# Late weights and normalisation rows loaded in a 120-row and an 8-row part, small loads issued earlier

## The chip, the cores and the metric

One core of a Trainium2 chip runs the whole program. The metric is device time of one execution in microseconds (us), as the median of repeated runs. The core has the engines TensorE (PE), VectorE (DVE), ScalarE (ACT), GpSimd (POOL) and SyncE (SP), and 16 DMA engines that they share. SP and ACT issue DMAs through hardware queues (q1 and q10 in the profile), POOL through a software queue (q0); q8 and q14 carry instructions.

## The reference, cut to what matters

One step of a one-layer decoder for a prompt of 256 rows and a sample of 8 rows, 1024 wide, in float32. After attention, the matrix memory and the output projection come

```
x   = layer_norm(ALPHA * x + g1 * mixed, ln1_g, ln1_b)
h2  = standardize(x) * (1 + sc2) + sh2
qry = h2 @ w_query                       # 1024 x 2048
half = qry . sub_keys ; two top-16 lists per head, their 256 sums, the best 16
idx = the 16 experts of a row and head ; g = softmax(best scores)
act = gelu(h2 . expert_u[idx])
f   = sum over 8 heads and 16 experts of (g * act) * expert_v[idx]
y   = layer_norm(ALPHA * x + g2 * f, ln2_g, ln2_b)
```

Each expert is a row of 1024 floats in the tables expert_u and expert_v, and each (row, head) picks 16 of 16384.

## The kernel before, in words

Rows go in three tiles: two of 128 prompt rows and one of the 8 sample rows. The expert part is cut into 17 units: one for each prompt tile and head, and a last one, half as long, for the sample. A unit has 16 steps (the last has 8). A step gathers 128 rows of expert_u, one to a partition (512 KB, `gather`, recorded at line 582), DVE multiplies them with h2 and sums (`dots`, line 1905), the unit's gelu and weights follow (`weights_of`), and for each step 128 rows of expert_v are gathered, which PE multiplies with the weights and sums in PSUM (`add_rows`, recorded at line 647; `add_sample` for the last unit). That is 528 gathers of 512 KB in all. POOL issues them one after the other; the two rings have 8 slots each for u and v, and POOL waits for a slot to be freed by DVE (u) or PE (v) and, at the start of a unit, for DVE's new indices (`idx_ready`, line 1876).

PE also computes the queries h2 @ w_query in four blocks of 512 columns. The first two blocks are loaded before the gathers. The other two use one place, WQ_LATE (2 MB, 128 partitions): the first is used in unit 0 and 1 (`late_queries` for c = 8 to 11), then PE signals `wq_used` (line 1109), SP loads the second, and PE waits for it before c = 12 in unit 2.

The last normalisation of a prompt tile (`finish`, line 1948) needs three tiles of 128 partitions x 1024: ln2_g, ln2_b and the prompt's g2, each one DRAM row repeated over the partitions (RA, lines 497 to 499). It runs on DVE, for tile 0 in the middle of the gathers (part 0 is the first to wait for `ln2_in`), for tile 1 behind unit 15. The sample's last normalisation (`finish_sample`) works on four quarters of 256 columns, each on 8 partitions, and needs 16 small loads of 8 rows x 256 floats: XQ from x, G2Q from the modulation rows in DRAM, LGQ and LBQ from ln2_g and ln2_b (lines 502 to 507).

The order of the loads is SP's program. Behind the second normalisation of prompt tile 1 (`h2_ready` 2, in `norm2`) SP issues the sample's modulation load (line 493), which the sample's `norm2` waits for. Behind the sample's `norm2` (`h2_ready` 3) it issues the first late weights and the three RA loads; behind `wq_used` the second late weights and then all 16 small loads. Every load is recorded at line 424, the helper `load`.

Of the kernel before, what the change touches and what calls it, by code (L numbers as in the profile page):

```python
# [32 lines left out]
P = 128  # L33
DM = 1024
KT = DM // P
SEQ = 256
NT = SEQ // P
NB = 8
# [14 lines left out]
N = 512  # L53
# [182 lines left out]
def build(nc, A, O):  # L236
    ctx = ExitStack()
    with ctx:
        made = {}

        def sems(name):
            if name not in made:
                made[name] = ctx.enter_context(nc.semaphore(name))
            return made[name]
# [14 lines left out]
        RA = sb("ra", 6144)  # L259
# [14 lines left out]
        Xv = X[:].rearrange("p (t n) -> p t n", t=3)  # L274
# [116 lines left out]
        WQ_LATE = MOD[:, DM:5 * DM]  # L391
# [29 lines left out]
        @block.sync  # L421
        def _(q):
            def load(dst, src, name):
                q.dma_start(dst, src).then_inc(sems(name), 16)

            def weights(n, w, j):
                if 4 <= n < BQ:
                    q.wait_ge(sems("blocks_used"), free_at(n))
                load(ring[:, SLOT[n], :].rearrange("p (k n) -> p k n", k=KT), w[:, :, j * N:(j + 1) * N], block_sem(n)[0])

            def ada(n, third, k):
                if n >= 4:
                    q.wait_ge(sems("blocks_used"), free_at(n))
                load(ring[:, SLOT[n], :].rearrange("p (k n) -> p k n", k=2),
                     w_ada[:, 2 * k:2 * k + 2, third * 2048:(third + 1) * 2048], block_sem(n)[0])

            load(RA[0:NB, 0:DM], A["c_sample"], "c_in")
            load(RA[NB:NB + 1, 0:DM], A["c_prompt"], "c_in")
            load(cst[:], A["consts"], "c_in")
            w_ada = A["w_ada"].rearrange("o (k p) n -> (o p) k n", p=P)  # L440
            w_in = A["w_in"].rearrange("o (k p) n -> (o p) k n", p=P)
            w_o = A["w_out"].rearrange("o (k p) n -> (o p) k n", p=P)
            for n in range(4):
                ada(n, 0, n)
            for j in range(2):
                weights(BI + j, w_in, j)


            q.wait_ge(sems("ptab_in"), 16)
            q.wait_ge(sems("blocks_used"), 4)  # L450

            def pages_in(pool, x, entries):

                rows = pool.rearrange("o g r h d -> (o g) r (h d)")
                pages = [q.value_load(ptab[0:1, e:e + 1]) for e in entries]  # L455
                if x >= 4:
                    q.wait_ge(sems("kv_used"), x - 3)
                for g, page in enumerate(pages):
                    at = (x % 4 * 4 + g) * N
                    q.dma_start(ring_t[:, 8192 + at:8192 + at + N],  # L460
                                rows[bass.ds(page, 1), :, :].rearrange("g r n -> (g r) n")).then_inc(sems(f"kv{x % 4}"), 16)

            for x in range(KQ):
                pages_in(A["cache_k"], x, [4 * x + g for g in range(4)])

            for c in range(16):
                for pg in (2 * c, 2 * c + 1):
                    pages_in(A["cache_v"], KQ + pg, [64 * (c // 8) + 16 * g + pg % 16 for g in range(4)])
                for n in {1: (13, 14, 15, 16, 17), 2: (18,)}.get(c, ()):
                    ada(n, 1 + (n - BA) // 4, (n - BA) % 4)  # L470
                if c in (8, 9):
                    weights(BO + c - 8, w_o, c - 8)
                if c == 9:
                    q.wait_ge(sems("ada_out"), 12)
                    q.dma_start(mods[:, 2 * DM:], MOD[0:NB + 1, 2 * DM:]).then_inc(sems("mods_out"), 16)
                elif c == 11:
                    q.wait_ge(sems("mods_out"), 16)
                    for v, n in enumerate((2, 4, 3)):
                        load(GV[:, v * DM:(v + 1) * DM], mods[NB:NB + 1, n * DM:(n + 1) * DM].partition_broadcast(P), "ln1_in")
                elif c == 13:  # L480
                    q.wait_ge(sems("state_T_out"), 1)
                    load(RA[:, 2 * DM:3 * DM], A["ln1_g"].partition_broadcast(P), "ln1_in")
                    load(RA[:, 3 * DM:4 * DM], A["ln1_b"].partition_broadcast(P), "ln1_in")
            w_q = A["w_query"].rearrange("o (k p) n -> (o p) k n", p=P)

            q.wait_ge(sems("kv_used"), 2 * KQ)
            load(SKN.rearrange("p (s d) -> p s d", s=2), A["sub_keys"].rearrange("o s n d -> (o n) s d"), "sk_in")
            for j in range(2):
                weights(BQ + j, w_q, j)
            q.wait_ge(sems("var_ready"), 6)  # L490
            load(MOD[0:NB, 2 * DM:3 * DM], mods[0:NB, 2 * DM:3 * DM], "ln1_in")
            q.wait_ge(sems("h2_ready"), 2)
            load(MOD[0:NB, 3 * DM:5 * DM], mods[0:NB, 3 * DM:5 * DM], "ln1_in")
            q.wait_ge(sems("h2_ready"), 3)
            q.wait_ge(sems("cs_stored"), 32)
            load(WQ_LATE.rearrange("p (k n) -> p k n", k=KT), w_q[:, :, 2 * N:3 * N], "wq_in")
            load(RA[:, 0:DM], A["ln2_g"].partition_broadcast(P), "ln2_in")
            load(RA[:, DM:2 * DM], A["ln2_b"].partition_broadcast(P), "ln2_in")
            load(RA[:, 2 * DM:3 * DM], mods[NB:NB + 1, 5 * DM:6 * DM].partition_broadcast(P), "ln2_in")
            q.wait_ge(sems("wq_used"), 1)  # L500
            load(WQ_LATE.rearrange("p (k n) -> p k n", k=KT), w_q[:, :, 3 * N:4 * N], "wq_in")
            for e in range(4):
                rows, cols = slice(32 * e, 32 * e + NB), slice(256 * e, 256 * e + 256)
                load(XQ[rows, :], Xv[0:NB, 2, cols], "ln2_in")
                load(G2Q[rows, :], mods[0:NB, 5 * DM + 256 * e:5 * DM + 256 * e + 256], "ln2_in")
                load(LGQ[rows, :], A["ln2_g"][:, cols].partition_broadcast(NB), "ln2_in")
                load(LBQ[rows, :], A["ln2_b"][:, cols].partition_broadcast(NB), "ln2_in")
            q.wait_ge(sems("y_ready"), 3)
            for e in range(2):
                load(O["y_sample"].rearrange("b o d -> (b o) d")[:, 256 * e:256 * e + 256], YQ[32 * e:32 * e + NB, :], "stored")  # L510
# [129 lines left out]
        def _(q):  # L640
# [460 lines left out]
            def late_queries(c):  # L1101

                if c % 4 == 0:
                    q.wait_ge(sems("wq_in"), 16 * (c // 4 - 1))
                q.wait_ge(sems("q_out"), c + 3)
                queries(c, bank[Q_BANK[c]], slice(0, R))
                if c == 11:
                    E.sync()
                    q.sem_inc(sems("wq_used"), 1)
# [384 lines left out]
        def _(q):  # L1494
# [453 lines left out]
            def finish(t, part):  # L1948

                g2 = RA[:, 2048:3072]  # L1950
                x, y = Xv[:, t, :], SN[:, 0:DM]
                var = mv[:, 2 * t + 1:2 * t + 2]
                if part:
                    E.after(done[t])
                if part == 0:
                    E.sync()
                    q.wait_ge(sems("ln2_in"), 48 + 256)
                    E.wait("f_ready")
                    for e in range(2):
                        E.op(v.tensor_tensor(y[:, e * N:(e + 1) * N], bank[F_BANK[t] + e][:], g2[:, e * N:(e + 1) * N], ALU.mult))  # L1960
                elif part == 1:
                    E.op(v.scalar_tensor_tensor(y, x, ALPHA, y, ALU.mult, ALU.add))
                elif part == 2:
                    for e in range(2):
                        E.op(v.bn_stats(stats[:, t * 12 + 6 * e:t * 12 + 6 * e + 6], y[:, e * N:(e + 1) * N]))
                elif part == 3:
                    step(v.bn_aggr(mv[:, 2 * t:2 * t + 2], stats[:, t * 12:t * 12 + 12].rearrange("p (e n) -> p e n", e=2)))
                    E.op(v.tensor_scalar(var, var, EPS, None, ALU.add), "var2_ready")
                elif part == 4:
                    E.op(v.scalar_tensor_tensor(y, y, mv[:, 2 * t:2 * t + 1], RA[:, 0:DM], ALU.subtract, ALU.mult))  # L1970
                elif part == 5:
                    E.wait("rstd2_ready")
                    E.op(v.scalar_tensor_tensor(x, y, rstd[:, t:t + 1], RA[:, DM:2 * DM], ALU.mult, ALU.add), "y_ready")
                done[t] = E.last
# [78 lines left out]
```

## Time and profile before

| | |
|---|---|
| median of 3 runs | 1117.96 us (1117.9 to 1118.08) |
| the profiled execution, its own time | 1116.8 us |
| its span | 1115.0 us, 1.8 us less than its time |
| busy in the span: PE, DVE, POOL, ACT | 865.3, 752.2, 627.3, 101.4 us |
| DMA | 413.21 MB, mean 371 GB/s over the span |
| chain that ended last, largest shares | DMA 42%, POOL 19%, PE 11%, DVE 10% |

The chain is the work that ended last, followed back from the last instruction. Its largest parts are gathers in flight (DMA) and their issue on POOL. Times below are from the start of the span.

### The profile page before, as it was taken

What the parts mean: (1) busy time and instruction counts of PE and PEld (TensorE: products, weight loads), DVE (VectorE), ACT (ScalarE), POOL (GpSimd) and SP (SyncE); (2) the same over time, 40 slices, a digit from 0 to 9 for tenths busy, and PEclk for the clock granted to TensorE, in tenths of its full rate; (3) what the DMA queues carried; (4) which work ended last, traced back from release to release, by engine and by line L of the source; (5) the groups of instructions that cost most, each with busy time, mean ns of one, the idle gap of its engine ahead of it and who ended that gap; (6) DMA issues with size and microseconds to landing.
All of it is one profiled execution on the core that took longest, in us unless ns stands there. A gap on an engine that the chain in (4) does not pass through costs nothing.

```text
span 1115.0 us, 10117 instructions
## 1 busy us (share of the span) xinstructions
PE 865.3 (78%) x3007; PEld 317.8 (29%) x3007; DVE 752.2 (67%) x1708; ACT 101.4 (9%) x320; POOL 627.3 (56%) x608
## 2 busy tenths in 40 slices
PE   2899994788698783987888777777777777777776
PEld 0565633344422373322232111111111111111111
DVE  2368888444575698876675867777886767776754
ACT  0111111461100120000000000000000000000000
POOL 0045557930000037777677677777677777777672
PEclk9899996688798987899999899999999999999999
DMA  9989999689999459999999999999999999999995
GB/s 323 388 265 378 387 393 390 247 337 334 341 319 366 160 206 407 395 410 406 390 408 410 409 410 408 409 410 409 410 410 410 409 409 410 409 409 410 408 404 210
DMA packets 141612, 413.21 MB, mean 371 GB/s; under 512 B 14891, under 2 KB 21968, under 8 KB 138452
## 3 DMA queue, kind: packets, MB, share of 16 engines
q0 software_dynamic: 76608, 278.97, 63.2%
q1 hardware_dynamic: 49828, 110.13, 27.3%
q10 hardware_dynamic: 15122, 23.47, 6.0%
q8 instruction: 24, 0.39, 0.1%
q14 instruction: 30, 0.25, 0.1%
HBM read 406.18 MB, written 6.37 MB: 370 GB/s over the span
## 4 chain that ended last, share of the span: by engine, by line
DMA 42%; POOL 19%; PE 11%; DVE 10%; issue 9%; SPq 6%; ACT 2%; ACTq 0%; POOLq 0%; DVEq 0%; PEldq 0%
DMA ring<-in_expert_v,vidx 17%; POOL ring L582 16%; DMA ring<-in_expert_u,idx 14%; DMA ring<-in_cache_k 7%; PE bank L647 5%; PE bank L644 4%; SPq L460 4%; DMA ring<-in_w_ada 3%; DMA ring<-in_cache_v 2%; DVE ring L1905 2%; SPq L455 2%; DVE ra L1564 1%; POOL ht L548 1%; POOL mod L546 1%; PE bank L655 1%
## 5 line engine op out<-in xcount | busy, mean ns | idle before, releaser
L647 PE MATMUL bank<-ring,mix 128*32 128x512 f32 (+1 forms) x1088 | 462.0, 605 | 128.8 <-DMA ring<-in_expert_v,vidx 120.4
L1905 DVE CUSTOM_DVE_ANT_0 ring<-ring,bank 128x1024 f32<-128x1024 f32 x256 | 311.6, 1219 | 170.1 <-DMA ring<-in_expert_u,idx 168.2
L582 POOL DMA_INDIRECT ring<-in_expert_u,idx x264 | 250.5, 949 | 106.9 <-issue 64.1
L582 POOL DMA_INDIRECT ring<-in_expert_v,vidx x256 | 243.2, 950 | 83.9 <-issue 60.8
L647 PEld LDWEIGHTS bank<-ring,mix 128*32 128x32 f32 (+1 forms) x1088 | 89.2, 110 | 466.1 <-DMA ring<-in_expert_v,vidx 287.4
L538 POOL TENSOR_TENSOR ra<-ra 128x1024 f32<-128x1024 f32 x32 | 75.0, 2346 | 85.9 <-DVE ra L1564 85.9
L526 POOL TENSOR_TENSOR small<-small 128x1 f32<-128x1 f32 (+1 forms) x9 | 6.0, 669 | 170.3 <-DVE small L1815 144.1
L644 PE MATMUL bank<-ht,ring 128*128 128x264 f32 (+2 forms) x448 | 94.6, 376 | 4.6 <-DVE w L1554 2.6
L1564 DVE TENSOR_TENSOR ra<-ring,bank 128x2048 f32<-128x2048 f32 x32 | 73.1, 2287 | 34.4 <-PE bank L644 19.6
L644 PE MATMUL bank<-ring,ht 128*128 128x512 f32 (+1 forms) x240 | 85.6, 638 | 2.6 <-ACT ht L1380 1.5
L644 PEld LDWEIGHTS bank<-ht,ring 128*128 128x128 f32 x448 | 80.6, 205 | 18.3 <-issue 4.8
L644 PEld LDWEIGHTS bank<-ring,ht 128*128 128x128 f32 (+1 forms) x240 | 32.7, 170 | 52.3 <-issue 50.8
L644 PE MATMUL bank<-ring,small 128*9 128x512 f32 x192 | 32.6, 805 | 14.8 <-DMA ring<-in_w_ada 14.4
L647 PE MATMUL bank<-ring,lt 128*8 128x512 f32 x256 | 35.1, 651 | 10.7 <-DMA ring<-in_cache_v 10.3
L1576 DVE TENSOR_REDUCE w<-ra 128x32 f32<-128x1024 f32 x32 | 38.9, 1214 | 2.6 <-POOL ra L538 1.5
L655 PE MATMUL bank<-cst,mix 128*128 128x128 f32 (+1 forms) x40 | 10.1, 349 | 34.6 <-DVE mix L1939 31.0
L644 PE MATMUL bank<-ht,mod 128*128 128x264 f32 x128 | 30.6, 393 | 0.0
L1447 ACT ACTIVATE small<-small 128x16 f32<-128x16 f32 (+1 forms) x17 | 3.7, 215 | 274.0 <-DVE small L1920 274.0
L644 PEld LDWEIGHTS bank<-ht,mod 128*128 128x128 f32 x128 | 23.7, 190 | 10.6 <-issue 7.0
L1905 DVE DVE_READ_ACCUMULATOR2_ANT small<- 128x1 f32 x264 | 21.9, 83 | 0.0
L1407 ACT ACTIVATE small<-small 128x16 f32<-128x16 f32 x17 | 5.3, 310 | 172.5 <-DVE small L1862 172.5
L655 PEld LDWEIGHTS bank<-cst,mix 128*128 128x128 f32 (+1 forms) x40 | 6.1, 175 | 50.8 <-DVE mix L1939 44.7
(334 smaller groups left out, 740.8 us busy)
## 6 DMA issues: line engine op xcount, KB each, us to landing
ring<-in_cache_k SPq DMA_DIRECT2D x128, 256.0 KB, 8.9
ring<-in_cache_v SPq DMA_DIRECT2D x128, 256.0 KB, 5.6
ring<-in_w_ada SPq DMA_DIRECT2D x10, 2048.0 KB, 10.3
ring<-in_w_in ACTq DMA_DIRECT2D x5, 2048.0 KB, 14.8
ring<-in_expert_u,idx POOLq DMA_INDIRECT x264, 13.1
ring<-in_w_in SPq DMA_DIRECT2D x2, 2048.0 KB, 20.5
ring<-in_w_ada ACTq DMA_DIRECT2D x2, 2048.0 KB, 10.8
ring<-in_w_out SPq DMA_DIRECT2D x2, 2048.0 KB, 11.9
```

The source lines that it names most:

```text
L455: pages = [q.value_load(ptab[0:1, e:e + 1]) for e in entries]
L460: q.dma_start(ring_t[:, 8192 + at:8192 + at + N], rows[bass.ds(page, 1), :, :].rearrange("g r n -> (g r) n")).then_inc(sems(f"kv{x % 4}"), 16)
L538: E.op(g.tensor_tensor(part[:, :, 0:AD // 2], part[:, :, 0:AD // 2], part[:, :, AD // 2:], ALU.add), "kp_folded")
L546: step(g.tensor_tensor(TAP[:, :, 0:SEQ - sh], QKT[:, 8:16, 0:SEQ - sh], cwv[:, :, j:j + 1].broadcast_to([P, 8, SEQ - sh]), ALU.mult))
L548: step(g.tensor_tensor(QK[:, :, sh:SEQ], QK[:, :, sh:SEQ], TAP[:, :, 0:SEQ - sh], ALU.add))
L582: nc.gpsimd.indirect_dma_start(ring_t[:, to:to + DM], None, table, bass.IndirectOffsetOnAxis(index[:, at:at + 1], 0)).then_inc(sems(f"{rin ...
L644: return nc.tensor.matmul(out, lhsT, rhs, start=start, stop=stop)
L647: return nc.tensor.matmul(out, lhsT, rhs, start=False, stop=False, skip_group_check=True)
L655: return nc.tensor.transpose(out, in_, cst[0:rows, C_EYE:C_EYE + rows])
L1564: E.op(v.tensor_tensor(KP[x % 2].rearrange("p (g n) -> p g n", g=4), pages, bank[4 + b % 2][:].unsqueeze(1).broadcast_to([P, 4, AW]), ALU. ...
L1576: E.op(v.tensor_reduce(LK[b % 2][:, x % 4 * 32:(x % 4 + 1) * 32], KP[x % 2].rearrange("p (x d) -> p x d", d=AD)[:, :, 0:AD // 2], AX, ALU. ...
L1905: E.op(v.tensor_tensor_reduce(out=u, in0=u, in1=h2, scale=1.0, scalar=0.0, op0=ALU.mult, op1=ALU.add, accum_out=w[:, k:k + 1]), "u_slot_free")
```

## The change

The two loads of WQ_LATE and the three loads of RA are each cut in two: partitions 0 to 119 in one DMA and partitions 120 to 127 in another. The twelve small loads of G2Q, LGQ and LBQ move up behind `h2_ready` 2; the four of XQ, which read the sample's x, move up behind `h2_ready` 3 and the RA loads. The counts of three semaphores follow (32 for each block of weights, 96 + 256 for the normalisation's loads). The same bytes are loaded to the same places.

```diff
             q.wait_ge(sems("h2_ready"), 2)
             load(MOD[0:NB, 3 * DM:5 * DM], mods[0:NB, 3 * DM:5 * DM], "ln1_in")
-            q.wait_ge(sems("h2_ready"), 3)
-            q.wait_ge(sems("cs_stored"), 32)
-            load(WQ_LATE.rearrange("p (k n) -> p k n", k=KT), w_q[:, :, 2 * N:3 * N], "wq_in")
-            load(RA[:, 0:DM], A["ln2_g"].partition_broadcast(P), "ln2_in")
-            load(RA[:, DM:2 * DM], A["ln2_b"].partition_broadcast(P), "ln2_in")
-            load(RA[:, 2 * DM:3 * DM], mods[NB:NB + 1, 5 * DM:6 * DM].partition_broadcast(P), "ln2_in")
-            q.wait_ge(sems("wq_used"), 1)
-            load(WQ_LATE.rearrange("p (k n) -> p k n", k=KT), w_q[:, :, 3 * N:4 * N], "wq_in")
-            for e in range(4):
-                rows, cols = slice(32 * e, 32 * e + NB), slice(256 * e, 256 * e + 256)
-                load(XQ[rows, :], Xv[0:NB, 2, cols], "ln2_in")
+            quarters = [(slice(32 * e, 32 * e + NB), slice(256 * e, 256 * e + 256)) for e in range(4)]
+            for e, (rows, cols) in enumerate(quarters):
                 load(G2Q[rows, :], mods[0:NB, 5 * DM + 256 * e:5 * DM + 256 * e + 256], "ln2_in")
                 load(LGQ[rows, :], A["ln2_g"][:, cols].partition_broadcast(NB), "ln2_in")
                 load(LBQ[rows, :], A["ln2_b"][:, cols].partition_broadcast(NB), "ln2_in")
+            q.wait_ge(sems("h2_ready"), 3)
+            q.wait_ge(sems("cs_stored"), 32)
+
+            late = WQ_LATE.rearrange("p (k n) -> p k n", k=KT)
+            parts = (slice(0, 120), slice(120, P))
+            for rows in parts:
+                load(late[rows], w_q[rows, :, 2 * N:3 * N], "wq_in")
+            for rows in parts:
+                count = rows.stop - rows.start
+                load(RA[rows, 0:DM], A["ln2_g"].partition_broadcast(count), "ln2_in")
+                load(RA[rows, DM:2 * DM], A["ln2_b"].partition_broadcast(count), "ln2_in")
+                load(RA[rows, 2 * DM:3 * DM], mods[NB:NB + 1, 5 * DM:6 * DM].partition_broadcast(count), "ln2_in")
+            for rows, cols in quarters:
+                load(XQ[rows, :], Xv[0:NB, 2, cols], "ln2_in")
+            q.wait_ge(sems("wq_used"), 1)
+            for rows in parts:
+                load(late[rows], w_q[rows, :, 3 * N:4 * N], "wq_in")
...
-                    q.wait_ge(sems("wq_in"), 16 * (c // 4 - 1))
+                    q.wait_ge(sems("wq_in"), 32 * (c // 4 - 1))
...
-                    q.wait_ge(sems("ln2_in"), 48 + 256)
+                    q.wait_ge(sems("ln2_in"), 96 + 256)
```

## Rows read from the trace of the kernel before

**Rows 1.** Windows view: stretch, its length, TensorE clock, DMA busy share, GB/s.

```profile
411.00:412.00 1.00, 1.00 0.70 102
412.00:413.00 1.00, 1.00 0.72 242
...
517.00:536.00 19.00, 0.91 1.03 402
536.00:543.00 7.00, 1.00 1.04 338
...
545.00:1094.00 549.00, 0.99 1.03 409
1094.00:1099.00 5.00, 1.00 1.02 406
1099.00:1100.00 1.00, 1.00 0.51 205
1100.00:1101.00 1.00, 1.00 0.20 82
1101.00:1107.00 6.00, 1.00 0.07 28
```

**Rows 2.** Timeline of PE at the end of the span.

```profile
1087.03 12.13 PE L647 MATMUL bank<-ring,mix 128*32 128x512 f32 x36 [0.66 <-DMA ring<-in_expert_v,vidx]
...
1107.27 0.62 PE L647 MATMUL bank<-ring,mix 128*8 128x256 f32 x8 [0.62 <-DMA ring<-in_expert_v,idx]
```

**Rows 3.** Timeline of POOL: the last gather issued.

```profile
1094.28 0.94 POOL L582 DMA_INDIRECT ring<-in_expert_v,idx  x1 [0.31 <-issue]
```

**Rows 4.** DMA view of 420 to 517, 700 to 800: us to landing of gathers.

```profile
ring<-in_expert_u,idx POOLq DMA_INDIRECT x43, 6.7
...
ring<-in_expert_u,idx POOLq DMA_INDIRECT x40, 14.1
```

**Rows 5.** DMA view of 545 to 1094: instruction queues, packets, MB, share of 16 engines.

```profile
q8 instruction: 8, 0.13, 0.1%
q14 instruction: 12, 0.10, 0.0%
```

**Rows 6.** DMA view of 518 to 535: SP's queue, packets, MB, share of 16 engines.

```profile
q1 hardware_dynamic: 1012, 2.07, 32.0%
```

**Rows 7.** DMA view of 385 to 398: all packets, and SP's queue.

```profile
DMA packets 17, 0.08 MB, mean 6 GB/s; under 512 B 8, under 2 KB 8, under 8 KB 8
...
q1 hardware_dynamic: 16, 0.07, 1.4%
...
mod<-mods SPq DMA_DIRECT2D x1, 64.0 KB
```

**Rows 8.** Timeline of SP's issues.

```profile
378.63 7.37 SPq L424 DMA_DIRECT2D mod<-mods  x2
399.80 0.40 SPq L424 DMA_DIRECT2D mod<-in_w_query  x1
...
516.99 0.38 SPq L424 DMA_DIRECT2D mod<-in_w_query  x1
...
518.21 0.47 SPq L424 DMA_DIRECT2D sn<-mods  x1
518.72 0.30 SPq L424 DMA_DIRECT2D sn<-in_ln_g  x1
519.07 0.30 SPq L424 DMA_DIRECT2D sn<-in_ln_b  x1
519.41 0.66 SPq L424 DMA_DIRECT2D sn<-x  x1
```

**Rows 9.** Timeline of DVE: the sample's second normalisation starts.

```profile
388.54 1.27 DVE L1805 TENSOR_TENSOR mix<-bank,mod 8x512 f32<-8x512 f32 x2 [2.85 <-DMA mod<-mods]
```

**Rows 10.** DMA view of 517 to 540: the second late weights, us to landing.

```profile
mod<-in_w_query SPq DMA_DIRECT2D x1, 2048.0 KB, 19.7
```

**Rows 11.** Timeline of PE: the first use of the second late weights.

```profile
539.06 3.83 PE L644 MATMUL bank<-ht,mod 128*128 128x264 f32 x16
```

## The prediction

> **What bounds the kernel now.** I read the stretches first. From 411 us to the end the kernel gathers experts, and from 545 to 1094 the 16 DMA engines move 409 GB/s at a busy share of 1.03 [rows 1]: they are full, and no other engine's work is the limit there. Then the end: the rate falls from 406 to 205 GB/s in 1099 to 1100, to 82 in the next microsecond, and stays at 28 from 1101 to 1107 [rows 1]. One engine of 16 moves 409 / 16 = 25.6 GB/s. So three engines still work at 1100.5, and **one engine alone** works for the last 6 us. PE waits for that engine: its last step starts at 1107.27 behind a gather [rows 2], although that gather was issued at 1094.28 [rows 3], 13 us before. The kernel ends when its slowest DMA engine ends, some 6 us after the second slowest.
>
> How did one engine fall behind, if each gather gives every engine the same? The time from issue to landing is 6.7 us before 517 and 14.1 us in 700 to 800 [rows 4]; part of this is queue that the second late weights leave, part is the lag. What is not spread evenly are the instruction packets: 8 and 12 packets with 0.23 MB from 545 to 1094 [rows 5]. If one engine carried them all, it would lose 0.23 MB / 25.6 GB/s = 9 us; the lag seen is of that size. I read it as one engine that also serves instructions.
>
> **The change, part by part.** (1) The second late weights, 2 MB in the full stretch. In 518 to 535 SP's queue moves 2.07 MB and takes 32.0% of 17 us on each engine, 5.4 us [rows 6]; for the whole 2.10 MB that is 5.5 us of every engine. A load of 8 rows shows how few rows are spread: in 385 to 398 a load of 64 KB (8 rows of 8 KB) is 16 packets, of which 8 are under 512 B, so 8 of data and 8 end marks [rows 7]; each row went to an engine of its own. 128 rows give 8 to each of 16 engines, and 120 is 15 times 8. So I take it that 15 engines carry the 120 rows as before, that one carries none, and that the 8 left go one each to eight engines. The spared engine gains between 0 (if 120 rows are still spread over 16, or if another engine is the late one) and 5.5 us; I take 5.5, the row of this very load.
>
> The eight engines of the rest load pay an eighth more, 5.5 / 8 = 0.7 us each.
>
> (2) The first late weights and the three RA loads, issued from 399.80 on [rows 8], are done when the rate drops to 102 and 242 GB/s in 411 to 413, with the first gathers just coming [rows 1]. Work spared before this gap mostly finds no gather to do: worth 0 to 1.2 us (what the gap leaves idle: 0.75 us in the first microsecond, 0.4 in the second) and I take 0. The eighth more that eight engines get here (2 MB and 1.5 MB at 25.6 GB/s are 9 us an engine, so 1.1 us) ends in the same gap: 0 to 1.1 us, taken as 0. Three more issues of rows and one of weights at 0.3 to 0.6 us each lie in SP's wait from 402 to 517.
>
> (3) The small loads. From 536 to 543 the rate is 338 instead of 410 GB/s [rows 1], while the 16 loads of 8 KB pass: 7 us x 72 / 410 = 1.2 us of all engines, or 2.5 us of each if only eight carry them. Twelve move up behind the modulation load at 386. SP issues three of them in about 1.2 us (0.47 + 0.30 + 0.30 and the gaps [rows 8]), twelve in 4.8 us, done by 391; its next issue is at 399.80, so no wait becomes later. The DMA engines are empty there: 17 packets in 13 us [rows 7]. What must not suffer is the modulation load itself, which DVE waits 2.85 us for [rows 9]; it stays ahead on the queue, so 0, at most one issue of 0.5 us. The four XQ loads (0.66 us of issue each [rows 8]) go behind the RA loads, into 403 to 411. So up to 2.5 - 0.7 = 1.8 us comes off eight engines. By itself that moves the end by nothing, since the late engine decides.
>
> **The sum.** The late engine ends at 1107.2; without 5.5 us of work at 1101.7. The next engine ends at about 1101.2 [rows 1], so the next limit is 6 us away and 5.5 fits under it. The steps behind it follow one for one: PE's nine steps from 1087.03 [rows 2] start from a gather that the same engine holds up. POOL need not issue earlier: 1094.28 plus the 6.7 us of an unlagged landing [rows 3, 4] is 1101.0. The profiled execution would take 1116.8 - 5.5 = 1111.3 us; the median lies 1.2 above that execution, so 1117.96 - 5.5 = **1112.5**. With the spare of (2) and relief of the eight engines up to 7 us could go, 1111.0. If the lag is partly made good by stalls today, 4 us stay, 1114.0.
>
> **A rule against it.** The 8-row load shows each row on its own engine [rows 7], but no row shows a load of 120. The Trainium skill, page "DMA: Bandwidth & Descriptors", section "Rules for kernel authors", says of two transfers to disjoint partition halves "Don't bother — they serialize", and asks for one transfer of 128 partitions: by that rule the sum is the null case below. The same page, section "Why a DMA increments its semaphore by 16 and not by 1", has a load spread over the largest number up to 16 that divides its rows, the lowest-numbered engines first: 15 for 120. The trace agrees with 8 for 8 rows and shows nothing for 120. Its section "Latency and other measured facts" calls engines 7 and 15 usually slower; one engine late by 6 us agrees.
>
> **Rivals.** (a) *Null*: the spared engine isn't the late one, or none is spared. For it: no view names an engine, so the match of the two is not in the rows. Against it: if the late engine were one of the eight that the small loads use, it would have 2.5 us more on top of the instruction packets' 9, against some 6 seen over the next engine. The sum: late engine 0 (or +0.7 - 1.8 if it is one of the eight), time 1116.9 to 1118.5. (b) *Half*: the engine is spared, but while the weights pass it runs out of issued gathers and idles, since others free the slots; POOL is 6.7 us ahead at 517 [rows 4], so up to 3 of the 5.5 us could be lost: 1114 to 1116. Against it: POOL keeps issuing and the landing time grows to 14.1, so gathers are queued. (c) *Slower*: the second weights come too late. They land 19.7 us after 516.99, at 536.7 [rows 8, 10], and PE uses them at 539.06 [rows 11]: 2.4 us to spare. The rest load stands behind the 120 rows; its 8 packets an engine, each in turn with a gather's packet, are some 2 us. If it takes 8 us instead, PE stands still for 5.6 us, and with v's slots full for about 2.5 us of it POOL stops: 1117.96 + 2.5 to + 4, 1120.5 to 1122. It decides from about 5 us of delay on. Nothing else in the change waits longer.
>
> **Chances.** A measurement here can tell about 0.2%, 2.2 us, from no change. That the spared engine is the late one is a judgement: exactly one engine has a lag, exactly one is spared, and rows 120 to 127 are the last share, where loads of few rows don't reach; I say four in five. Main case (1111.0 to 1114.0) 0.74, half 0.06, null 0.16, slower 0.04. Main and half are faster by over 0.2%, null is within. From 1110.6 to 1116.0 holds the first two, 0.80.
>
> **What would show it.** Right: the stretch with one engine alone at the end shrinks from 6 us to under 1.5; the landing time in 700 to 800 falls from 14.1; the 338 GB/s behind the second weights is gone; the last gather lands some 7 us after its issue. Wrong: the tail at 28 GB/s is as long as before (null), or shorter while the last issue is no earlier and the rate dips near 540 (half), or PE waits for the weights at 539 (slower).

## The result, and the profile after

The changed kernel takes **1134.03 us** (median of 4, 1133.56 to 1135.8) beside 1118.02 us of the kernel before in the same comparison (median of 4, 1117.9 to 1119.42): a ratio of 1.0143 [1.0124, 1.0162]. It is 16 us slower; the forecast was 1112.5, faster. The profiled execution took 1133.56 us, with a span of 1131.8.

The page of the changed kernel, its span and its DMA total, and then the windows view (columns as in [rows 1]):

```profile
span 1131.8 us, 10122 instructions
...
DMA packets 141647, 413.21 MB, mean 365 GB/s; under 512 B 14926, under 2 KB 22003, under 8 KB 138487
...
400.00:430.00 30.00, 0.89 0.89 205
405.00:410.00 5.00, 0.63 1.00 195
410.00:415.00 5.00, 1.00 1.06 179
528.00:560.00 32.00, 0.79 1.03 321
560.00:1094.00 534.00, 0.99 1.03 409
...
1118.00:1123.00 5.00, 1.00 0.08 29
```

The bytes are the same 413.21 MB, and in the long stretch from 560 on the rate is the 409 GB/s of [rows 1]. Two stretches are new. From 405 to 415, while the first late weights and RA are loaded, the engines are **full (share 1.00 and 1.06) and move 195 and 179 GB/s**. From 528 to 560, while the second late weights pass, they move 321. A full share with half the rate means that each packet takes longer; no engine waits for work. And the end is as it was: from 1118 to 1123 one engine alone works at 29 GB/s, as from 1101 to 1107 in [rows 1].

How much is lost can be worked out from these rows. In 528 to 560 it is 32 us x (410 - 321) / 409 = 7.0 us; the 1.2 us of the dip at 536 to 543 in [rows 1] is gone in exchange. For the first stretch the same window of the kernel before is needed, since [rows 1] shows only two microseconds of it:

```profile
400.00:430.00 30.00, 0.89 0.95 351
```

30 us x (351 - 205) / 409 = 10.7 us fewer bytes moved by 430. Of this, 2.6 us is only that the first gather starts at 412.36, not 409.74 (below); 8.1 us are left. So 8.1 + 7.0 - 1.2 = 13.9 us come from the two stretches.

The timeline of POOL, the first and the last gather issued, and the timeline of PE around the first use of the second late weights and at the end:

```profile
412.36 1.06 POOL L590 DMA_INDIRECT ring<-in_expert_u,idx  x1 [8.92 <-DVE idx L1884]
...
1110.84 0.94 POOL L590 DMA_INDIRECT ring<-in_expert_v,idx  x1 [0.30 <-issue]
...
539.18 3.62 PE L655 MATMUL bank<-ring,mix 128*32 128x512 f32 x4 [3.12 <-DMA ring<-in_expert_v,vidx]
...
555.06 3.30 PE L655 MATMUL bank<-ring,mix 128*32 128x512 f32 x4 [3.25 <-DMA ring<-in_expert_v,vidx]
558.29 4.08 PE L652 MATMUL bank<-ht,mod 128*128 128x264 f32 x16
...
1123.83 0.62 PE L655 MATMUL bank<-ring,mix 128*8 128x256 f32 x8 [0.62 <-DMA ring<-in_expert_v,idx]
```

PE waits up to 3.25 us at a time, and it waits for **gathers**, not for the weights: the matmuls on them at 558.29 (at 539.06 in [rows 11]) show no wait. The last gather is issued 16.6 us later than in [rows 3] and PE's last step behind it starts 13 us after that, as before.

**A yardstick.** The stage ahead of the gathers varies from execution to execution, also between kernels with the same code there: the first gather starts at 409.4 in one kernel below and at 412.8 in another, with nothing different ahead of it. So traces are compared by the gather part: from the first gather's start on POOL to the end of the span. It is 1115.0 - 409.74 = 705.3 us before and 1131.8 - 412.36 = 719.4 us after: +14.2 us, in agreement with the 13.9 above. This is what the table in the next section lists for each kernel.

### The profile page after: what moved, and what is told of

Its sections match the earlier page's. It is cut to its first block, busy times and chain, and to the rows that moved or that the text cites. A ratio compares the mean times of both kernels' runs of the same rounds, so it can differ in the third digit from the quotient of the medians.

```text
span 1131.8 us, 10122 instructions
## 1 busy us (share of the span) xinstructions
PE 863.1 (76%) x3007; PEld 319.2 (28%) x3007; DVE 753.0 (67%) x1708; ACT 101.0 (9%) x320; POOL 628.0 (55%) x608
## 2 busy tenths in 40 slices
DMA packets 141647, 413.21 MB, mean 365 GB/s; under 512 B 14926, under 2 KB 22003, under 8 KB 138487
## 4 chain that ended last, share of the span: by engine, by line
DMA 41%; POOL 18%; DVE 12%; PE 11%; issue 9%; SPq 7%; ACT 2%; ACTq 0%; POOLq 0%; DVEq 0%; PEldq 0%
DMA ring<-in_expert_v,vidx 16%; DMA ring<-in_expert_u,idx 15%; POOL ring L590 15%; DMA ring<-in_cache_k 6%; PE bank L652 5%; PE bank L655 5%; SPq L460 4%; DVE ring L1913 3%; DMA ring<-in_w_ada 3%; SPq L455 2%; DVE ra L1572 1%; POOL ht L556 1%; DMA ring<-in_cache_v 1%; POOL mod L554 1%; PE bank L663 1%
## 5 line engine op out<-in xcount | busy, mean ns | idle before, releaser
L652 PEld LDWEIGHTS bank<-ht,ring 128*128 128x128 f32 x448 | 80.1, 204 | 18.3 <-issue 4.8
## 6 DMA issues: line engine op xcount, KB each, us to landing
ring<-in_w_ada ACTq DMA_DIRECT2D x2, 2048.0 KB, 10.7
```

Of the source, the lines that this page charges most:

```text
L652: return nc.tensor.matmul(out, lhsT, rhs, start=start, stop=stop)
```

## The experiments

The theories. A: the loads of 120 + 8 (or of other numbers of rows) are slow because the rows that are written at one time lie in few groups of partitions. B: they are slow because 15 engines carry what 16 did, or because there are more loads. C: the moved small loads cost the time. Apart from these: which engine is the late one at the end.

| kernel | ratio to before | gather part, us | against before |
|---|---|---|---|
| before | 1 | 705.3 | |
| the change | 1.0143 [1.0124, 1.0162] | 719.4 | +14.2 |
| move | 0.9987 [0.9971, 1.0004] | 704.1 | -1.1 |
| split | 1.0135 [1.0108, 1.0162] | 720.8 | +15.5 |
| second_only | 1.0054 [1.0028, 1.0080] | 710.9 | +5.7 |
| half64 | 1.0102 [1.0070, 1.0135] | 715.3 | +10.1 |
| c16 | 1.0069 [1.0046, 1.0092] | 714.4 | +9.1 |
| s8 | 1.0005 [0.9984, 1.0026] | 707.3 | +2.0 |
| s7 | 1.0014 [0.9990, 1.0037] | 705.9 | +0.6 |
| p8 | 1.0030 [1.0008, 1.0052] | 709.3 | +4.0 |
| p15 | 1.0033 [1.0005, 1.0060] | 709.1 | +3.8 |
| p7 | 1.0019 [0.9999, 1.0039] | 709.3 | +4.0 |
| early | 0.9935 [0.9910, 0.9960] | 698.7 | -6.5 |

Between 1112.7 and 1124.4 us were measured for the kernel before beside these kernels, so the ratios have wide intervals, and the gather part, of one execution each, is taken as the finer measure. In every row the two agree to within 2 us of 1118 (s8: +2.0 by the gather part, +0.6 by the ratio; p7: +4.0 and +2.1), so gather parts that differ by less than that are not told apart. The edits of the first seven are shown against the changed kernel; the counts that the semaphores wait for follow in each and are left out.

**move**: the small loads as in the change, every load whole.

```diff
-            parts = (slice(0, 120), slice(120, P))
-            for rows in parts:
+            for rows in (slice(0, P),):
...
-            for rows in parts:
+            for rows in (slice(0, P),):
```

> The small loads are moved as in the change, all loads of weights and normalisation rows stay whole (128 rows). Theory A (the packets of the split loads are slow because engines write into the same group of partitions) and theory B (a load on 15 engines is slow) both expect no loss here: 1115.5 to 1118.5 us, and 400 GB/s or so in 405 to 410. Theory C (the moved small loads are what costs, by sitting ahead of the first weights) expects 1128 us or more.

**split**: the loads cut as in the change, the sixteen small loads in their old place behind the second late weights.

```diff
-            for e, (rows, cols) in enumerate(quarters):
-                load(G2Q[rows, :], mods[0:NB, 5 * DM + 256 * e:5 * DM + 256 * e + 256], "ln2_in")
...
+            for e, (rows, cols) in enumerate(quarters):
+                load(XQ[rows, :], Xv[0:NB, 2, cols], "ln2_in")
+                load(G2Q[rows, :], mods[0:NB, 5 * DM + 256 * e:5 * DM + 256 * e + 256], "ln2_in")
```

> All five loads in 120 plus 8 rows, the small loads stay behind the second weights. Theories A and B expect all of the loss: 1131 to 1137 us, with 180 to 210 GB/s in the microseconds after the first late weights are issued. Theory C expects 1117 to 1119 us.

**second_only**: as move, but the second late weights as 120 + 8.

```diff
-            for rows in parts:
+            for rows in (slice(0, P),):
...
-            for rows in parts:
+            for rows in (slice(0, 120), slice(120, P)):
```

> Small loads moved, only the second late weights in 120 plus 8 rows. From the changed kernel's trace (300 to 326 GB/s for some 28 us in which the kernel before had 400 and, with the small loads, 338): theories A and B expect 6 to 8 us over the kernel with the moved loads alone, so 1123 to 1126 us; the rest of the loss, 8 to 10 us, then belongs to the first late weights and the normalisation rows. If one stretch alone makes the loss, this run shows 1117 or 1133.

Windows view, move, split and second_only in turn:

```profile
405.00:410.00 5.00, 0.51 1.02 392
...
530.00:545.00 15.00, 0.91 1.03 406
```

```profile
405.00:410.00 5.00, 0.57 1.00 204
```

```profile
405.00:410.00 5.00, 0.84 1.04 386
...
530.00:545.00 15.00, 0.60 1.04 282
```

What follows: the moved loads cost nothing, so C falls. With whole loads the stretch at 405 runs at 392 GB/s and the one at 530 at 406; where only the second load is cut, only the second stretch is slow (282). The cut second weights cost 710.9 - 704.1 = 6.8 us, the cut first weights and RA the rest up to the changed kernel, 719.4 - 710.9 = 8.5 us. The windows of the section before gave 7.0 and 8.1 us for the same two stretches.

**half64**: as the change, but 64 + 64 rows, so that every engine has the same share of both parts.

```diff
-            parts = (slice(0, 120), slice(120, P))
-            for rows in parts:
+            for rows in (slice(0, 64), slice(64, P)):
```

> Small loads moved, the five loads in 64 plus 64 rows: the 16 engines carry both halves, 4 rows each. Theory A (a half reaches half of the places that 128 rows reach) expects the loads to be as slow as with 120 plus 8, 180 to 230 GB/s after the first late weights, and 1128 to 1136 us. Theory B (15 engines) expects full rate, about 400 GB/s, and the time of the kernel with the moved loads alone.

```profile
405.00:410.00 5.00, 0.52 1.05 232
410.00:415.00 5.00, 1.00 1.08 219
```

The windows view again: 219 to 232 GB/s. SP's queue in the DMA view of 395 to 430:

```profile
q1 hardware_dynamic: 1600, 3.70, 49.3%
```

1600 packets are two halves of 64 rows in 8 pieces, six halves of 64 rows in one piece, 16 end marks for each of these eight loads, and the four XQ loads with 16 packets each. So each half has 16 end marks, none of the 16 engines is spared, and the rate is still little over half. That speaks against B's 15 engines.

**c16, s8, s7**: as move, but the first late weights as eight loads of 16 rows. A load of so few rows has one row for each engine, as the load of 8 rows in [rows 7] has, so which rows are written at one time is known. In c16 they are 16 neighbours, in s8 they lie 8 apart, in s7 7 apart (seven loads; the eighth has the 16 neighbours that are left, 112 to 127).

```diff
-            for rows in parts:
+            for rows in tuple(slice(16 * j, 16 * j + 16) for j in range(8)):
```

```diff
-            for rows in parts:
+            for rows in tuple(slice(j, P, 8) for j in range(8)):
```

```diff
-            for rows in parts:
+            for rows in tuple(slice(j, j + 106, 7) for j in range(7)) + (slice(112, P),):
```

> Small loads moved; only the first late weights are cut, into 8 loads of 16 neighbouring rows, so each of the 16 engines has one row in each load and no engine is spared. Theory A (what counts is how far apart the rows are that the engines write at one time) expects this to be slower still than 120 plus 8: 16 neighbouring rows at a time, some 100 to 150 GB/s in 405 to 415, and 5 to 15 us more from the first gather's issue to the end than the kernel with whole loads (704 us there). Theory B (a load that 15 engines carry is slow) expects 390 to 410 GB/s and 704 us, as in the kernel with whole loads; the extra 7 issues are 3 us of SP.

> As the last, but each of the 8 loads takes 16 rows that are 8 apart (j, j+8, j+16, ...): by the reading of theory A this is what 120 rows in runs of 8 neighbouring rows per engine do at each moment. Theory A expects the half rate of the split loads, 180 to 220 GB/s in 405 to 412, and 4 to 6 us more from first gather to end than 704 us. Theory B expects full rate, and that the number of rows per load doesn't matter.

> Small loads moved; the first late weights in 7 loads of 15 rows that are 7 apart (r, r+7, ...) and one load of the last 16 rows: 15 engines carry 105 rows, as in the changed kernel, but the rows written at one time are scattered. Theory A (the places written at one time) expects 330 to 400 GB/s for the first seven loads, the 2 KB packets near 84 ns for most engines, a slow end of 2 us for the 16 neighbouring rows, and 704 to 706 us from the first gather to the end. Theory B (15 engines) expects the half rate of 120 plus 8, 180 to 220 GB/s, and 708 us or more.

Windows view and, in a last line for s8 and s7, SP's queue in the DMA view of 402 to 424 (packets, MB, share of 16 engines): c16, s8, s7.

```profile
405.00:410.00 5.00, 0.55 1.08 118
410.00:415.00 5.00, 1.00 1.06 118
```

```profile
405.00:410.00 5.00, 0.52 1.06 222
410.00:415.00 5.00, 1.00 1.09 209
...
q1 hardware_dynamic: 1648, 3.70, 68.2%
```

```profile
405.00:410.00 5.00, 0.70 1.04 277
410.00:415.00 5.00, 1.00 1.05 252
...
q1 hardware_dynamic: 1648, 3.70, 61.2%
```

All three have eight loads and all engines, full; s8 and s7 have the same number of packets, 1648, and the same bytes. Only the distance of the rows differs, and the rate is 118, 209 to 222, or 252 to 277 GB/s (s7 with its slow last load in it), beside 392 for the whole load in move. So neither the number of engines nor the number of loads sets the rate: **A holds, B falls.** In the gather part c16 loses 10.3 us against move, s8 3.1 and s7 1.7. The last two are not told apart by time (medians 1119.13 and 1119.5 us); their rates are.

Two things did not come as expected. s7's 252 to 277 GB/s are below the 330 to 400 of its expectation, and s8 loses 3.1 us, not 4 to 6. The expectation of s7 also speaks of 15 rows to a load, but its slices have 16 (0, 7, ... 105), as the 1648 packets say, so s7 is no test of 15 engines. No kernel gives 15 engines spread rows; half64 shows that the rate halves without a spared engine.

One rival of A is left: in c16, s8 and s7 the distance of the rows in DRAM changes together with that of the partitions. The normalisation rows tell the two apart, since each of their loads reads one and the same DRAM row for all partitions, cut or whole. SP's queue while they pass, cut in the changed kernel (DMA view of 416 to 420) and whole in s8 (416 to 418):

```profile
q1 hardware_dynamic: 232, 0.84, 88.9%
```

```profile
q1 hardware_dynamic: 210, 0.74, 92.6%
```

A packet has 3.5 to 3.6 KB in the mean, so these are rows of 4 KB and end marks, not the weights' pieces of 2 KB. Cut, they take 3.56 us of each engine for 0.84 MB, 4.2 us for a MB; whole, 1.85 us for 0.74 MB, 2.5, beside as few gathers (7.7% and 7.5% of the time). That is 1.7 times from the same source, so the distance in DRAM is not needed for the slow loads.

The Trainium skill, page "SBUF — State Buffer", section "Door 1: The DMA port swizzle (why `[64,N]` ≈ `[32,N]`)", says that bandwidth depends on how many of 16 ports the partitions reach, that four neighbouring partitions share a port, and that within each half of 64 partitions those 32 apart share one too. By its map 16 neighbours reach 4 ports, rows 8 apart 8, and rows 7 apart 14 or 15. The order of the three kernels agrees, and the sizes of the first two too: 118 and 209 to 222 beside 392 are 0.30 and 0.53 to 0.57, where the map gives 0.25 and 0.5 (an estimate; some gathers pass in the same time). The size of the third does not: 252 to 277 are 0.64 to 0.71, where 14 or 15 of 16 ports would be 0.88 to 0.94, an estimate too; why stays open.

What of the 120 rows? If each of 15 engines has a run of 8 neighbouring rows, then at any time rows 8 apart are written, as in s8, and the rates agree: 195 and 179 after, 204 in split, 209 to 222 in s8. Which rows an engine gets in a load of 120 no view shows; that it is a run is inferred from this agreement.

**p8, p15, p7**: the kernel before, with seven copies added late in the gathers, from one DRAM tensor to a scratch one, of 8, 15 or 7 rows of 16 KB each. They touch no partitions, they load those engines that loads of so many rows use, and they spare the others.

```diff
+        probe = dram("probe_rows", (P, 4 * DM))
...
+            q.wait_ge(sems("w_ready"), 14)
+            w_a = A["w_ada"].rearrange("o k n -> (o k) n")
+            for j in range(7):
+                load(probe[8 * j:8 * (j + 1), :], w_a[8 * j:8 * (j + 1), DM:5 * DM], "probe")
```

> The kernel before, with 7 extra copies of 8 rows of 16 KB from DRAM to DRAM behind unit 13's weights (about 990 us), so that eight engines get 115 KB, some 4.5 us, more near the end. If the late engine is one of these eight, the stretch in which it works alone at 25 to 29 GB/s stays about 6 us, eight engines are still busy for some 4 us before it, and the end comes 3 to 5 us later (708 to 710 us from the first gather's issue instead of 705). If it is one of the other eight, the stretch alone shrinks to 1 to 3 us, and the end stays within 1 us.

> As the last with copies of 15 rows of 16 KB, so that 15 engines get 4.5 us more. If the late engine is the one that is spared (as the prediction took it), the stretch alone shrinks from 6 us to 1 to 3 us and the end stays within 1 us of 705 us from the first gather's issue. If the spared engine is another, the late engine gets 4.5 us more too, its stretch alone stays about 6 us and the end comes 3 to 5 us later.

> As the copies of 8 and 15 rows, with 7 copies of 7 rows: seven engines get 4.5 us more. With 8 rows the end came 4.0 us later, so the late engine is one of the eight. If the end now comes 3 to 5 us later than 705 us from the first gather's issue, the late engine is one of the seven; if it stays within 1.5 us, the late engine is the eighth, the only one that 8 rows reach and 7 don't.

DMA view of 983 to 1003, us to landing of u's gathers in the kernel before; then SP's queue and the same landing in p15 and in p7, each with the one engine alone at the end (windows view):

```profile
ring<-in_expert_u,idx POOLq DMA_INDIRECT x8, 13.7
```

```profile
q1 hardware_dynamic: 210, 1.72, 20.4%
...
ring<-in_expert_u,idx POOLq DMA_INDIRECT x7, 17.7
...
1104.00:1110.00 6.00, 1.00 0.08 32
```

```profile
q1 hardware_dynamic: 98, 0.80, 9.5%
...
ring<-in_expert_u,idx POOLq DMA_INDIRECT x8, 17.8
...
1104.00:1110.00 6.00, 1.00 0.08 30
```

210 packets are seven times 15 rows and 15 marks, 98 are seven times 7 and 7: a row to an engine, as in [rows 7]. An engine that is reached carries 7 x 16 KB, which at 25.6 GB/s is 4.5 us. A gather lands when its slowest engine has brought its part. Before the copies, in 970 to 980, the landing is 13.0 to 13.1 us in all four kernels. Had the late engine been spared, its lag would have covered the copies, and the landing would have stayed at 13.7; this takes the lag to be no smaller at 990 than at the end, where it is 6 us and a gather lands after 13. It rose by 4.0 us with 15 rows and by 4.1 with 7, and the gather part grew by 3.8 and 4.0, in p7 by twice the 2.0 us that its 0.80 MB would be if all 16 engines shared them at 410 GB/s (the ratio has 2.1 us there, so it is the landing that carries the argument). **The late engine is among those that copies of 7 rows reach**, and copies of 15 rows don't spare it. p8 agrees (landing 17.6 us, gather part +4.0), but the 4 us of eight busy engines that were expected ahead of its tail are not there; the last section says why.

**early**: as move, but the second late weights (2 MB) have a place of their own, four free tiles of 4 KB a partition, and three quarters of them are issued before the first late weights, the last quarter behind the RA loads; the wait for `wq_used` goes. Against the kernel before:

```diff
+        WQ_LAST = (MOD[:, 0:DM], MOD[:, 5 * DM:6 * DM], RA[:, 3 * DM:4 * DM], RA[:, 4 * DM:5 * DM])
...
+            q.wait_ge(sems("cs_stored"), 32)
+            q.wait_ge(sems("stored"), 192)
+            for j in (0, 1, 3):
+                load(WQ_LAST[j].rearrange("p (k n) -> p k n", k=2), w_q[:, 2 * j:2 * j + 2, 3 * N:4 * N], "wq_last_in")
...
+            load(WQ_LAST[2].rearrange("p (k n) -> p k n", k=2), w_q[:, 4:6, 3 * N:4 * N], "wq_last_in")
...
-            q.wait_ge(sems("wq_used"), 1)
-            load(WQ_LATE.rearrange("p (k n) -> p k n", k=KT), w_q[:, :, 3 * N:4 * N], "wq_in")
...
+                    wk, at = (w, k * N) if c < 12 else (WQ_LAST[k // 2], k % 2 * N)
```

> A version that follows from the runs so far: small loads moved, all loads whole (128 rows), and the second late weights go to four places of 4 KB a partition that are free by then (mod 0 to 1023 and 5120 to 6143, ra 3072 to 5119), three of them issued in the empty stretch before 400 us, the fourth behind the normalisation rows, so that 2 MB leave the full stretch. If the gathers are bound by the late DMA engine, each byte it doesn't carry there counts: the second block is 5 to 5.5 us of it, of which 0.5 MB (1.3 us) comes back at the start; expected 699 to 701 us from the first gather's issue to the end, against 704 with the moved loads alone, and a ratio to the kernel before of 0.993 to 0.996. If POOL's issue or the 16 slots bind instead, the gain is under 1 us.

SP's timeline, the first gather on POOL, and the windows view of early:

```profile
400.03 0.91 SPq L425 DMA_DIRECT2D mod<-in_w_query  x2
400.98 0.47 SPq L425 DMA_DIRECT2D ra<-in_w_query  x1
...
414.47 0.44 SPq L425 DMA_DIRECT2D ra<-in_w_query  x1
...
419.56 1.06 POOL L590 DMA_INDIRECT ring<-in_expert_u,idx  x1 [8.92 <-DVE idx L1882]
...
517.00:536.00 19.00, 1.00 1.03 408
536.00:543.00 7.00, 1.00 1.02 408
```

It is the fastest kernel of the study: 1111.13 us (median of 12) beside 1118.36 for the kernel before, 0.9935 [0.9910, 0.9960]. From 517 to 543 gathers alone pass at 408 GB/s, and the gather part is 704.1 - 698.7 = 5.4 us shorter than in move, in one execution each. That is the price of one whole 2 MB load in the full stretch, as the 5.5 us of [rows 6] had it. The execution shown took 1120.03 us itself, since its first gather started 10 us later than in the kernel before; SP's modulation load was issued at 388.47 there, not at 378.63 [rows 8], ahead of everything that the edit touches.

## Why the prediction was wrong

**The step that failed** is the first term: "15 engines carry the 120 rows as before, that one carries none". That 15 carry them holds, the rest doesn't. SP's queue (and the gathers' q0) in the DMA view, the second late weights in move (517 to 540) and after (528 to 560), and the first weights and RA (402 to 424), also of both:

```profile
q0 software_dynamic: 1968, 7.17, 78.9%
q1 hardware_dynamic: 1040, 2.10, 24.0%
...
q1 hardware_dynamic: 1536, 3.70, 44.5%
```

```profile
q0 software_dynamic: 2240, 8.15, 80.4%
q1 hardware_dynamic: 1047, 2.10, 22.8%
...
ring<-in_expert_u,idx POOLq DMA_INDIRECT x12, 20.9
...
q1 hardware_dynamic: 1446, 3.56, 79.7%
```

Whole, the load is 1040 packets: 128 rows of 8 pieces and 16 end marks. Cut, it is 1047: 120 x 8 and 15 marks, 8 x 8 and 8 marks. So the shares are those of the prediction. What each packet costs is not. For the load of this term, 22.8% of 32 us are 7.3 us of each engine, where whole it takes 24.0% of 23 us, 5.5. With what the gathers beside it lose (below), the term that was to gain 5.5 us **cost 6.8** (second_only against move). The first weights and RA show the packets' price more plainly: in 402 to 424 the loads take 79.7% of 22 us, 17.5 us of each engine for 3.56 MB, where move takes 44.5%, 9.8 us for 3.70 MB: 4.93 against 2.65 us for a MB, **1.9 times**. "As before" gave the packets of a cut load the time of a whole one; I had a row for the time of the whole load and one for the shares of a small one, and put them together.

**The bound that was missing.** The spared engine was to gain "between 0 ... and 5.5 us". No row excluded a loss, and the load of 120 rows was the one new thing whose rate no row showed. The range therefore ended at 1116.0, where the half case ends. The null case (to 1118.5) and the slower one (to 1122) lay beyond it, and no case reached 1134, since none had a slower packet.

**The second weights** slowed the gathers too, which the prediction hadn't in any case: in 528 to 560 gathers take 80.4% of 32 us for 8.15 MB, 3.16 us for a MB, beside 78.9% of 23 us for 7.17 MB, 2.53, in move, and the landing is 20.9 us beside 15.0 there. Over 8.15 MB that is 5.1 us, and with 7.3 - 5.5 = 1.8 for the load itself 6.9, the 6.8 of second_only. Each engine brings a part of every gather, so a gather is late when one engine is. PE's waits of 3 us are this.

**The first weights and RA** were taken as 0, with up to 1.1 us either way, since they end "in the same gap". At half the rate they don't: 3.56 MB at 403 GB/s (the kernel before, 405 to 410) are 8.8 us, at 195 GB/s 18.3, and the first gathers queue behind them. The term measured 8.5 us.

**Which engine is late.** "That the spared engine is the late one" had four chances in five; it fell by itself. The lag at the end is as long after the change, copies of 15 rows don't spare the late engine (p15), and p7 puts it among those that copies of 7 rows reach. The null rival gave as its reason that no view names an engine; that reason was right, its time was not. My argument that it can't be one of the eight, as it would then be late by more, took for granted that the whole 0.23 MB of instruction packets are on one engine; that is still only argued.

**The landing time** of 14.1 us is not what the second weights leave, as the prediction had it in part. The landing of u's gathers in the DMA view of 700 to 800, in the changed kernel and in early, and early's end in the windows view:

```profile
ring<-in_expert_u,idx POOLq DMA_INDIRECT x39, 13.8
```

```profile
ring<-in_expert_u,idx POOLq DMA_INDIRECT x39, 14.2
...
1103.00:1109.00 6.00, 1.00 0.08 30
```

In early no weights pass from 517 to 543, yet the landing is that of the kernel before (14.1) and one engine still ends 6 us alone. The sign that the landing "falls from 14.1" came true by 0.3 us in a kernel that is 16 us slower, so it tells nothing. Whether work spared on one engine at 520 would move the end is open; early shows it for all 16 together.

**The rule against it** had one sum for a cut load, the null case. The Trainium skill, page "DMA: Bandwidth & Descriptors", section "Rules for kernel authors", gives "Don't bother — they serialize" for two transfers to disjoint halves. half64 is that very case, and its +10.1 us in the gather part says that the advice holds and the reason is too mild: halves cost more than the whole. The Trainium skill's page "SBUF — State Buffer", named above, is the one that bears on the change, and I had not drawn on it. It speaks of the partitions that a transfer reaches, and 120 rows reach all 16 ports of its map; that the rows written at one time are what counts is taken from c16, s8 and s7.

**Rivals.** The slower one, PE waiting for the second weights, was not the mechanism: PE shows no such wait after the change (in split one of 0.46 us). Its sign was right by another cause.

**What was right.** One engine alone sets the end: the tail is there in all kernels of which it is shown. The stretch is full, so a whole load less in it pays in full (early, 5.4 us by the 5.5 of [rows 6]). The dip behind the second weights is gone in move (406 GB/s over 530 to 545), and the small loads hide ahead of the gathers. The prediction had their move as worth nothing by itself; the gather part is 1.1 us shorter in move, in one execution, and the ratio's interval still holds 1.

**Open.** Which rows an engine gets in a load of 120; which of the engines that copies of 7 rows reach is the late one, and whether the instruction packets make it so; why the stage ahead of the gathers ends up to 10 us later in some executions. No run here bears on these.

## What to carry to other kernels

A DMA's share of the engines and the rate of its packets are two terms: before a load is cut by partitions, ask where the rows lie that are written at the same time, and bound its rate from below by what so few rows at a time can reach (half of the whole load's rate for rows 8 apart, 0.30 of it for 16 neighbours), not from above by what the whole load takes. A busy share near 1 with half the usual GB/s is the sign of it. Where the queue is full for a whole stretch, what pays is to take bytes out of that stretch into an idle one (2 MB, 5.4 us here), not to deal them out differently within it.

## What was not expected of the hardware

That rows 7 apart load faster than rows 8 apart, with the same bytes, packets and engines (252 to 277 against 209 to 222 GB/s), and that 16 neighbouring rows go at 118; only the expectations of c16 and s7, written after the change's result, had this direction. That a slowly written load makes the gathers' own packets take a quarter longer in the same stretch (3.16 against 2.53 us for a MB), though the gathers write all 128 partitions. And that the late engine's lag at the end isn't simply the sum of what it has more: in p7 it carries 4.5 us that nine others don't have, and yet it ends 6 us alone, as in the kernel before. The lag is made good on the way. Windows view of p7, and POOL's timeline in the same stretch:

```profile
1003.00:1015.00 12.00, 1.00 1.03 410
1015.00:1030.00 15.00, 1.00 0.88 346
```

```profile
1017.14 0.96 POOL L593 DMA_INDIRECT ring<-in_expert_u,idx  x1 [5.58 <-DVE idx L1887]
```

POOL stands still for 5.6 us at the start of a unit, behind DVE's indices, and for some microseconds engines run dry: 15 us x (410 - 346) / 410 = 2.3 us of all engines, which is 4.2 us of each if only the nine that are not reached run dry. In p15 the same stretch runs at 405 GB/s, and its 1.72 MB are 4.2 us at 410 GB/s by themselves. In p8 the rate falls in the same way, to 278 GB/s in 1020 to 1025. So p7 and p15 come to the same 4 us by different ways, and it is the landing time, not the time of the end, that tells in p7 which engines are reached.
